# Second token tile scaled by GpSimd and ScalarE, and five reorderings around the second layer's attention, in a two-layer trunk on one core

## What was changed

1. *Tile 1 of norms 4 and 5.* GpSimd multiplies X by the gains (four products of 128x512, kv_norm_g first) as soon as each half of X is added; VectorE only makes the reciprocal (`kv_scale`); ScalarE scales the two products by it (two operations of 128x1024, function Copy). The four `apply_gain` of tile 1 leave VectorE.
2. *TensorE at the entry.* The transposes of norm 4, tile 0, move between the last two pieces of the down product (`between`); those of norm 4, tile 1, between units 18 and 19 of tile 0, with those of norm 5, tile 1, behind unit 19.
3. *ScalarE and VectorE at the entry.* `split_hi(U_KV)` goes ahead of the last `ffn_h2_hi`; VectorE's low part of norm 4, tile 0, ahead of the last `add_tile`, and the split of unit U_KV+1 ahead of the low part of norm 5.
4. *Maxima.* In turn 0 VectorE no longer makes the low part of the unit behind 22; it does so in turn 1, behind the maxima of sets 2 and 3.
5. *Head copies.* In turn 7 ScalarE does `copy1` ahead of the exponentials, and `head_pair_hi(0)` at the end of turn 7; `head_pair_hi(1)` moves ahead of the squares of head 4. VectorE does `head_pair_lo(0)` at the start of turn 8.

```diff
--- before.py
+++ after.py
@@ -342,6 +342,7 @@
         mem_gain_in = sem("mem_gain_in")
         gain_in = sem("gain_in")
         mix_gain_in = sem("mix_gain_in")
+        kv_gained, kv_scale_ready = sem("kv_gained"), sem("kv_scale_ready")
         consts = sem("consts")
         scale_ready, tok_ready = sem("scale_ready"), sem("tok_ready")
         router_in, router_ready, router_hi = sem("router_in"), sem("router_ready"), sem("router_hi")
@@ -614,6 +615,14 @@
             pool.wait_ge(pv_ready, N0)
             pool.dma_start(mix_gain, mix_norm_g[1:2, :].to_broadcast([P, D])).then_inc(mix_gain_in, 16)
             load_gain(4, 16)
+            pool.wait_ge(mix_gain_in, 16)
+            pool.wait_ge(gain_in, 16 * 2)
+            for n, dst, g1 in ((4, hn, gain[:]), (5, tok, mix_gain)):
+                for h in range(2):
+                    cols = slice(512 * h, 512 * (h + 1))
+                    pool.wait_ge(x_added, 3 + h)
+                    g.tensor_tensor(dst[:, 1, cols], X[:, 1, cols], g1[:, cols], ALU.mult).then_inc(kv_gained, 1)
+            pool.wait_ge(kv_gained, 4)
             load_gain(6, 22)
             pool.wait_ge(gain_in, 16 * 3)
             for t in range(NT):
@@ -822,6 +831,8 @@
             def head_squares(h):
 
                 act.wait_ge(o_out, h + 1)
+                if h == DIFF_H - 1:
+                    act.wait_ge(o_squared, h)
                 for t in range(NT):
                     i = 4 * (h // 2) + 2 * t + h % 2
                     ins = a.activation(o_sq[:, t, :], tok[:, t, DV * h:DV * (h + 1)], ACT.Square,
@@ -871,19 +882,24 @@
                     ffn_silu(j, it)
                     split_hi(U_FFN + ffn_pos("D", j - 1), it)
                     split_hi(U_FFN + ffn_pos("G", j + 1), it)
+            split_hi(U_KV)
             ffn_h2_hi(FFN_STEPS - 1)
 
-            split_hi(U_KV)
             sqrt_table()
             for q in range(2):
                 sum_squares(q, x_added, 0)
             norm_sqrt(4, 0)
             split_hi(U_KV + 1)
             tile_fill_hi(4, 0)
-            for q in (2, 3):
-                sum_squares(q, x_added, 0)
+            sum_squares(2, x_added, 0)
+            sum_squares(3, x_added, 0)
             tile_fill_hi(5, 0)
             norm_sqrt(4, 1)
+            for n in (4, 5):
+                act.wait_ge(kv_scale_ready, 1)
+                act.wait_ge(kv_gained, 2 * (n - 4) + 2)
+                dst = (hn, tok)[n - 4]
+                a.activation(dst[:, 1, :], dst[:, 1, :], ACT.Copy, scale=stat[:, 4, 3, 1:2]).then_inc(hn_ready, 2)
             a.activation(warm[:], warm[:], ACT.Exp)
             tile_fill_hi(4, 1)
             tile_fill_hi(5, 1)
@@ -895,20 +911,24 @@
             for i, (_, (p, c), sets, _) in enumerate(TURNS1):
                 if i == 7:
                     head_sqrt(0)
-                if i == 8:
-                    head_pair_hi(0)
                 if i == 9:
                     head_sqrt(1)
                 if c == 1 and MEM_H <= i < 9:
                     split_hi(unit_of(p) + 3)
+                if i == 7:
+                    copy1(i)
                 for g in sets:
                     exp1(g)
-                copy1(i)
+                if i != 7:
+                    copy1(i)
                 if c == 1 and i < MEM_H:
                     split_hi(unit_of(p) + 3)
+                if i == 7:
+                    head_pair_hi(0)
+                if i == 9:
+                    head_pair_hi(1)
                 if i:
                     applied_act(i - 1)
-            head_pair_hi(1)
             applied_act(N1 - 1)
             head_sqrt(2)
             split_hi(U_MOE)
@@ -1433,6 +1453,11 @@
                 d.tensor_tensor(x2, rot[:, 2], rot[:, 3], ALU.add).then_inc(rot_ready, 1)
                 dve.wait_ge(rot_ready, count)
 
+            def kv_scale():
+
+                dve.wait_ge(norm_std, norm_count(4, 1))
+                d.reciprocal(stat[:, 4, 3, 1:2], stat[:, 4, 2, 1:2]).then_inc(kv_scale_ready, 1)
+
             def heads_T(j):
 
                 i = j // 2
@@ -1473,15 +1498,12 @@
                 for h in range(2):
                     apply_gain(n, X, 4, 0, h)
             add_tile(2)
+            tile_fill_lo(4, 0)
             add_tile(3)
-            tile_fill_lo(4, 0)
             split_lo(U_KV + 1)
+            norm_mean(4, 1, 2)
+            kv_scale()
             tile_fill_lo(5, 0)
-            norm_mean(4, 1, 2)
-            norm_scale(4, 1)
-            for n in (4, 5):
-                for h in range(2):
-                    apply_gain(n, X, 4, 1, h)
             tile_fill_lo(4, 1)
             tile_fill_lo(5, 1)
             split_lo(U_KV + 2)
@@ -1503,6 +1525,8 @@
                     heads_T(qk)
                 if i == 7:
                     take(p)
+                if i == 8:
+                    head_pair_lo(0)
                 if i >= MEM_H:
                     normalise1(i)
                 elif i % 2 == 0:
@@ -1515,10 +1539,10 @@
                     head_norm(1)
                 if qk is not None and i < 6:
                     heads_T(qk)
-                if i == 8:
-                    head_pair_lo(0)
                 for g in sets:
                     max1(g)
+                if i == 1:
+                    split_lo(unit_of(22) + 3)
                 if c == 1:
                     if p < P_OUT1 and i != 7:
                         take(p)
@@ -1528,7 +1552,7 @@
                     head_norm(0)
                 if i == 0:
                     split_lo(U_KV + 6)
-                if c == 1 and i < 9:
+                if c == 1 and 0 < i < 9:
                     split_lo(unit_of(p) + 3)
                 if i:
                     applied_dve(i - 1)
@@ -2118,7 +2142,7 @@
                                    [((wh[:, k, sl], wl[:, k, sl]), (hi[:, k, :], lo[:, k, :])) for k in range(KC)])
                 last.then_inc(unit_used, 1)
 
-            def ffn_down(j, it=0, moved=0, first=False, final=False, parts=(0, 1)):
+            def ffn_down(j, it=0, moved=0, first=False, final=False, parts=(0, 1), between=None):
 
                 c = U_FFN + ffn_pos("D", j)
                 if 0 in parts:
@@ -2135,6 +2159,8 @@
                                         for k, s in enumerate(sls)], start=first, stop=final)
                         if final and not (t == 1 and h == 1):
                             last.then_inc(acc_ready, 1)
+                        if between is not None and t == 1 and h == 0:
+                            between()
                 if 1 in parts:
                     last.then_inc(unit_used, 1)
 
@@ -2158,16 +2184,19 @@
             ffn_pair(turns - 1, final=True)
             for t in range(NT):
                 ffn_down(FFN_STEPS - 2, 0, 0, parts=(t,))
-                ffn_down(FFN_STEPS - 1, 0, 0, final=True, parts=(t,))
-
-            for t in range(NT):
-                if t:
-                    pe.wait_ge(fill_lo, int(FILL[4]) + 2)
-                tile_transposes(4, t)
-                tile_transposes(5, t)
-                for p in (18, 19):
-                    pe.wait_ge(fill_lo, int(FILL[4]) + 4 * t + 2 * (p - 17))
-                    project(p, (t,))
+                ffn_down(FFN_STEPS - 1, 0, 0, final=True, parts=(t,),
+                         between=(lambda: tile_transposes(4, 0)) if t else None)
+
+            tile_transposes(5, 0)
+            pe.wait_ge(fill_lo, int(FILL[4]) + 2)
+            project(18, (0,))
+            tile_transposes(4, 1)
+            pe.wait_ge(fill_lo, int(FILL[4]) + 4)
+            project(19, (0,))
+            tile_transposes(5, 1)
+            for p in (18, 19):
+                pe.wait_ge(fill_lo, int(FILL[4]) + 4 + 2 * (p - 17))
+                project(p, (1,))
             project(20)
             heads_T(0)
             project(21)
```

## The program it belongs to

```
layer 0: h = rmsnorm(x); q,k,v,f,qm = h @ w_in_a
         x += [forgetting attention (12 heads) | memory attention (4 heads)] @ w_out[0]
         x += swiglu(rmsnorm(x)) @ w_down          # dense, inner width 2816
         kd, vd = rmsnorm(x, kv_norm_g) @ w_kv_shared ; k1, k2 = rotary(kd)
layer 1: h = rmsnorm(x, mix_norm_g[1]); qd, qm = h @ w_q_b ; q1, q2 = rotary(qd)
         o = (softmax(q1 k1') - lam * softmax(q2 k2')) @ vd      # 6 heads
         x += [rmsnorm(o, subln_g) | memory attention] @ w_out[1]
         x += moe_swiglu(rmsnorm(x))               # 8 experts, top 2, inner width 3584
out = rmsnorm(x, final_norm_g)
```

## The kernel as it stood

| | |
|---|---|
| median of 3 runs | 1451.46 us (1451.25 to 1451.56) |
| the profiled execution | 1451.6 us, its span 1449.9 us |
| busy: PE / DVE / ACT / POOL | 98% / 79% / 66% / 3% of the span |
| the experts' stage | from about 482 us to the end |
| the part that the change touches | about 336 us to 460 us |

### One profiled run, no edit

How to read it: one execution, slowest core, us unless ns; L and a number is a source line. 1 busy time by engine, 2 the same in 40 slices (tenths; PEclk the granted TensorE clock), 3 DMA queues, 4 the chain that set the end, 5 groups by cost and what they waited for, 6 DMA issues and landing times.

```text
span 1449.9 us, 20488 instructions
## 1 busy us (share of the span) xinstructions
PE 1421.1 (98%) x7668; PEld 1206.3 (83%) x7668; DVE 1151.6 (79%) x1021; ACT 951.0 (66%) x873; POOL 41.6 (3%) x71
## 2 busy tenths in 40 slices
PE   7999999999998999999999999999999999999997
PEld 6997999998887788888888888888888888888885
DVE  6675555456776898898889888888888898988997
ACT  5545433435456677777777777777777777777775
POOL 2000000000001000000000000000000000001100
PEclk9999999999999999999999999999999999999999
DMA  9643455554532999999999999999999999999992
GB/s 303 213 132 132 148 186 185 197 196 161 175 117 106 344 375 378 385 377 370 384 377 382 384 368 384 379 376 374 386 370 383 378 377 376 375 388 365 323 372 112
DMA packets 207067, 438.38 MB, mean 302 GB/s; under 512 B 7216, under 2 KB 54320, under 8 KB 207008
## 3 DMA queue, kind: packets, MB, share of 16 engines
q1 hardware_dynamic: 202880, 423.65, 80.7%
q0 software_dynamic: 4128, 13.93, 2.7%
HBM read 431.79 MB, written 5.77 MB: 302 GB/s over the span
## 4 chain that ended last, share of the span: by engine, by line
PE 93%; DVE 3%; ACT 2%; issue 1%; DMA 0%; DVEq 0%; ACTq 0%; POOLq 0%
PE bank L1781 29%; PE bank L1783 29%; PE bank L1782 29%; PE bank L2373 2%; DVE wlo L1057 1%; ACT whi L667 1%; PE bank L1902 0%; PE bank L2285 0%; PE bank L1940 0%; PE bank L2215 0%; PE bank L1921 0%; PE bank L1966 0%; PE bank L1907 0%; DMA gain<-in_mem_norm_g_dram 0%; PE bank L1796 0%
## 5 line engine op out<-in xcount | busy, mean ns | idle before, releaser
L1057 DVE TENSOR_TENSOR wlo<-raw,whi 128x2048 fp32r<-128x2048 f32 x397 | 905.7, 2289 | 180.8 <-ACT whi L667 179.4
L667 ACT CAST whi<-raw 128x2048 fp32r<-128x2048 f32 x397 | 758.1, 1914 | 211.2 <-PE bank L1783 211.0
L1781 PE MATMUL bank<-whi,op_hi 128*128 128x512 f32 (+1 forms) x1176 | 442.6, 376 | 4.6 <-DVE op_lo L1410 2.1
L1783 PE MATMUL bank<-whi,op_lo 128*128 128x512 f32 (+1 forms) x1176 | 434.7, 370 | 0.0
L1782 PE MATMUL bank<-wlo,op_hi 128*128 128x512 f32 (+1 forms) x1176 | 434.2, 369 | 0.0
L1781 PEld LDWEIGHTS bank<-whi,op_hi 128*128 128x128 f32 x1176 | 221.7, 189 | 46.7 <-DVE wlo L1057 5.2
L1783 PEld LDWEIGHTS bank<-whi,op_lo 128*128 128x128 f32 x1176 | 221.6, 188 | 38.2
L1782 PEld LDWEIGHTS bank<-wlo,op_hi 128*128 128x128 f32 x1176 | 221.8, 189 | 35.3
L1781 PE MATMUL bank<-whi,h2T_hi 128*128 128x512 f32 x544 | 214.4, 394 | 0.9 <-DVE h2T_lo L1454 0.5
L1783 PE MATMUL bank<-whi,h2T_lo 128*128 128x512 f32 x544 | 212.6, 391 | 0.0
L1782 PE MATMUL bank<-wlo,h2T_hi 128*128 128x512 f32 x544 | 212.6, 391 | 0.0
(11 more groups left out here) (308 smaller groups left out, 787.3 us busy)
## 6 DMA issues: line engine op xcount, KB each, us to landing
raw<-in_w_gate_up_moe_dram SPq DMA_DIRECT2D x223, 1024.0 KB, 7.2
raw<-in_w_down_moe_dram SPq DMA_DIRECT2D x109, 1024.0 KB, 7.3
raw<-in_w_gate_up_dense_dram SPq DMA_DIRECT2D x22, 1024.0 KB, 5.3
raw<-in_w_down_dense_dram SPq DMA_DIRECT2D x11, 1024.0 KB, 5.1
raw<-in_w_in_a_dram SPq DMA_DIRECT2D x10, 1024.0 KB, 13.6
raw<-in_w_out_dram SPq DMA_DIRECT2D x8, 1024.0 KB, 5.0
raw<-in_w_kv_shared_dram SPq DMA_DIRECT2D x6, 1024.0 KB, 5.4
raw<-in_w_mem_kv_dram SPq DMA_DIRECT2D x4, 1024.0 KB, 6.3
```

The source lines that it names most:

```text
L667: a.copy(whi[:, c % SPLIT, :], src).then_inc(hi_ready, 1)
L1057: d.tensor_tensor(wlo[:, c % SPLIT, :], src, whi[:, c % SPLIT, :].bitcast(F32), ALU.subtract).then_inc(lo_ready, 1)
L1781: m.matmul(dst, sh, mh, start=start and i == 0, stop=False)
L1783: last = m.matmul(dst, sl, mh, start=False, stop=stop and i == n - 1)
```

## Measured

The kernel needs nearly the same time, 0.32% less.

The changed kernel takes 1447.43 us (median of 9 runs, 1446.67 to 1449.11) against 1451.56 us of the kernel before on the same chip (median of 9, 1451.0 to 1453.41): ratio 0.9968, 95% interval 0.996 to 0.9977, or 3.3 to 5.8 us less. Its profiled execution took 1446.67 us, the shortest of the nine, with a span of 1444.9 us, 5.0 us under the span of before.

A forecast was written before the change was run, and what follows sets the result against it. TensorE, busy 98% of the span, was taken as the bound. Terms -4.2 - 1.05 - 0.9 = -6.15 us, with allowance -5.65, took 1451.6 to 1445.95 us; median 0.14 lower, 1445.8 us; range 1444.8 to 1448.6 us.

The forecast's parts named there:

- rival 1: At the entry, GpSimd's second multiplication waits for VectorE's split: +1.5 us against the forecast, 1447.3 us; chance 0.20.
- Head copies, -4.2 us: Turn 7: copy ahead of exponentials removes TensorE's 2.67 us wait and a 1.7 us clock loss; about -4.2 us with smaller terms.
- Turn 9's wait: TensorE's wait at the last but one root of the head norm, counted as 0.9 us where it was 0.4.
- The 1.7 us for the clock: Slices behind turn 7's 2.67 us wait read 0.80 and 0.50; without the wait the clock should not fall, -1.7 us.
- Low part behind the maxima, -1.05 us: VectorE's maxima start 2.2 us earlier; TensorE's 1.71 us wait gives way to a new one of 0.65 us: gain 1.05 us.
- The entry, -0.9 us: TensorE starts unit 18 of tile 1 at 359.35 where it was 360.25: -0.9 us; bounds -1.2 to +0.6 us.
- the 1.2 us for a half: Each of GpSimd's four entry multiplications taken as 1.2 us, by elements, from a 2.39 us row for 128x1024.
- The allowance of 0.5 us for hand-overs: Five hand-overs had less than 0.3 us to spare; 0.1 us allowed for each, making -6.15 us into -5.65 us.
- Rival 2: At the entry, the clock falls behind TensorE's new 1.75 us wait: price 1.7 us, 1447.5 us; chance 0.14.
- Rivals 3 and 4: Turns 8 and 9 become VectorE's, 1447.3 us, chance 0.12; GpSimd's four entry multiplications cost by instruction, 1454.2 us, chance 0.04.

The follow-up runs named there:

- maxima kernel: The kernel before with only the low part moved behind the maxima: 1449.75 us, ratio 0.9983 against the kernel before.
- head parts alone: The kernel before with only turn 7's copy ahead of the exponentials, the head-pair copies moved and the squares' wait: 1448.09 us, ratio 0.9972.
- entry part alone: The kernel before with only the entry changes (scaling of tile 1 on GpSimd and ScalarE, new orders of TensorE and VectorE): 1453.77 us, ratio 1.0016.
- ScalarE's high parts first: The changed kernel with ScalarE writing hn's tile 1 high parts between its scalings of hn and tok: 1447.84 us, ratio 0.9973 against the kernel before.
- halves back to back: The changed kernel with VectorE's split of unit U_KV+1 as two successive instructions of 1024 columns: 1448.3 us, ratio 0.9974 against the kernel before.
- two edits: The changed kernel with mean and reciprocal between two split halves, and ScalarE's high parts of hn ahead of tok's scaling: 1445.3 us together; halves alone 1447.77 us.

## Review

### Why the prediction was right, and where it was not

The time lay in the range, 1.6 us above the forecast and outside the forecast's own range (1445.0 to 1446.6): what came was rival 1, which was given 0.20. By its steps:

- **Head copies, -4.2 us.** Measured -4.12 in the changed kernel, -4.39 alone. The wait of 2.67 us went whole, and the scores came up at 439.67 with no wait. Turn 9's wait was sized 0.9 and is 0.74 us. The 1.7 us for the clock is what a fall costs (1.56 measured), but the fall is not certain: the maxima kernel, with the same turn 7 as before, has the wait without it. The median of the head parts alone, -3.88 us, is the fairer figure for the expected gain.
- **Low part behind the maxima, -1.05 us.** Measured -1.11 and -1.14; the new wait was to be 0.65 us and is 0.61.
- **The entry, -0.9 us: this step failed.** It is +0.58 us. The step that failed is the 1.2 us for a half ("I take 1.2 us"), taken for all four products: the first, third and fourth do (1.29, and 2.49 for two), the second took 3.25. The row behind it lies beside VectorE instructions that read a bank, which don't hold GpSimd; it could not tell what happens beside a split. Rival 1 had the mechanism, its place and nearly its size: TensorE was to stand 2.3 us (2.02), unit 18's second pass to start at 360.85 (360.58, and 360.84 when the 0.26 us are added by which this execution came earlier to the entry), the time to be 1447.3 us (1447.43). That the last pair agrees to 0.1 us is in part luck: the sum held 0.5 us of allowance that was not needed, and the median of the changed kernel lies 0.76 us above its profiled execution, while the sum took the median before as 0.14 us below its own.
- The hold is what the Trainium skill states (SBUF — State Buffer, section "SBUF: two separate sides"): a VectorE instruction with two SBUF inputs and a GpSimd instruction that reads SBUF exclude each other, and whoever starts first keeps the shared ports for its whole instruction. The traces agree: 3.25 us behind the split, 1.30 without it, 2.89 for a split that comes second.
- **The allowance of 0.5 us for hand-overs** was not needed. The intervals sum to -4.65 us where the terms summed to -6.15; the difference is the entry's 1.5 us. By the medians the change is -4.03 us against the 1451.46 us that the forecast started from, 0.6 us less than by the intervals; that part stays open.
- **Rival 2 (the clock at the entry)** was given 0.14 and happened in three of the profiles with a wait of 2.0 to 2.1 us at the entry (the entry part alone, ScalarE's high parts first, halves back to back) and not in two (the changed kernel twice). Its price was over-sized for the changed kernel's order: 0.4 and not 1.7 us, since a later wait gives way. In the five profiles where the wait for hn was 0.7 to 1.1 us it stayed full.
- **Rivals 3 and 4** didn't come: no wait for probabilities or low parts over 0.9 us in turns 8 and 9, and no large fixed part in GpSimd's products.

Where it should have been weighed otherwise: the forecast and rival 1 differed by one question, whether GpSimd is held, and the trace had no row on it. A range bounded from rows (1.2 to 2.39 us a half) was too narrow at its upper end for an instruction that is released 0.17 us after a 2.29 us split begins.

### What to carry to other kernels

Before work goes to GpSimd, look at what VectorE runs at the moment when GpSimd is released: here a split with two operands in SBUF added 1.95 of its remaining 2.12 us, and low parts and additions that read a bank added nothing. If the two must meet, put short VectorE instructions and a wait between pieces of the long one, and see that the product held next is one with time to spare; cutting it without a gap did nothing here. And judge an edit on a chain by its next link: two edits here gained nothing or nothing certain alone and 2 us together.

### What the runs showed of the hardware

- The hold between GpSimd and VectorE outlasts one instruction: two halves back to back held GpSimd for both (3.33 us), while three short instructions (two of 0.15 us, one of 0.16) and an idle 0.47 us between them let it in (2.22 us). No run tells the short instructions from the idle time. The held instruction ends 1.13 to 1.16 us after the holder in all of them. The weight split is the only VectorE instruction with two operands in SBUF that met a GpSimd product here; that the place of its operands is what holds, and not another property of it, is likely from the low parts, which did not hold, but no run changes the place alone.
- The granted clock after one and the same wait differs between profiles: full behind 2.68 us in one, 0.50 behind 2.67 and 2.68 in two others; 0.50 behind 2.02, 2.03 and 2.09 us in three, full behind 2.02 in two. What decides it stays open. The waits of 1.76 us or less at the entry never had a fall behind them here, but at the kernel's start waits of 1.1 to 1.6 us have slices of 0.50 behind them in eight profiles, so the length of a wait alone does not decide.
- In the six other profiles the slices at the kernel's start read 1.00, though the products there follow each other every 0.21 us as in the slices of 0.50. So at the start a granted clock of 1.00 in the profile is no proof of full speed; the distance between products is the better witness. Behind the waits at the entry and in turn 7 the two agree.
- A fall costs what isn't covered by a later wait: 1.56 us in turn 7, 0.4 us at the entry where a wait of 0.93 us would have followed, and by my estimate 1.4 us at the entry where none would have.
